# Laying out a position bias with 16 transfers instead of 64 small products

## The chip, the cores and the metric

The kernel runs on one core of a Trainium2 chip. The metric is the device time of one execution in microseconds (us), from the first to the last instruction and what the device adds around it. TensorE is called PE here (PEld is its weight load), VectorE DVE, ScalarE ACT, GpSimd POOL, and SyncE SP, which issues nearly all transfers (DMA).

## What is computed

A two-layer encoder for 256 tokens of width 1024, in float32. Layer 0 projects the normed input, mixes tokens by 12 heads of neighbourhood attention on a 4 x 64 grid beside 4 heads of attention to a memory of 256 rows, projects back and applies a dense SwiGLU. Layer 1 has gated linear attention, again beside memory heads, and a top-2-of-8 expert SwiGLU, which takes two thirds of the time. The change concerns the position bias of the first mixer:

```python
mem_kv = rms_norm(mem, mem_norm) @ w_mem_kv            # first work of the kernel
u = rms_norm(x, even_norm1)
q, k, v, qm = split(u @ even_w_in)                      # (256, 2560)
s = q_row @ k_band * scale + rpb[:, dr, dc]             # rpb: 12 heads x 15 rows x 31 columns
s = where(col_mask, s, -inf)                            # 16 of 64 columns are seen by a query
o = softmax(s) @ v_band
h = x + concat([o, memory_attention(qm, mem_k, mem_v)]) @ even_w_out
```

For two query rows at a time (128 partitions, 64 columns each) the kernel keeps one table `bias` of 128 partitions x 72 x 64: for each of the 12 heads and of 6 row offsets the value of rpb at column offset key minus query, with the column mask added.

## The kernel before

Weights come as half blocks of 1 MB into six places of `raw` ("slots", numbered in the order of use: 0 and 1 are mem_kv, 2 to 11 the five pairs of even_in, then even_out and so on). SP issues them in that order, up to six ahead. Each is cut in two parts, so that products of float32 can run as three passes: ACT rounds the slot to `w_hi` (L541, `high_to`), DVE takes the rest to `w_lo` (L973, `low_to`), and PE multiplies (`mul3`, L1508 to L1510). Every engine's order is written out by hand: `step` on ACT and on DVE says after which half block which copies, exponentials (`exps`, L584), scalings (`probs_scaled`) and low parts (`mixed_low`) stand, and ahead of which cut. So on ACT the cut of slot 6 stands ahead of the exponentials of the first heads, and on DVE the low part of slot 6 stands behind their scaling and ahead of the second `in0_copy` (L1117).

SP issues mem, a first part of the constant table `cst`, the gains, mem_kv's first half, x, mem_kv's second half, then the shift table and four copies of rpb (each 31 partitions x 180 values), the first pair of even_in, the rest of `cst`, the router, the expert slot tables, g_norm, and the other weights.

PE begins with a transpose of the gains, `turn(0)` (the normed memory), the first half of the mem_kv product, `turn(1)` (the normed x), the other half, and then `in0_block(b, half)`, ten half blocks of the input projection, with scores, transposes and value products of the heads between them. `in0_block(2, 0)`, the fifth, uses slot 6.

The bias is made on PE: `bias_products` multiplies shifted 0/1 matrices (cut from the shift table) by rpb, split in two parts, one product of 72 columns for each of 64 key columns (L1633), in groups of seven. `bias_copy` on DVE adds the mask on the way out of PSUM (L1072), ten times. They stand between the half blocks; the bias is used first by `scores_shifted(2)`, some 86 us into the run.

Of the kernel before, what the change touches and what calls it, by code (L numbers as in the profile page):

```python
# [18 lines left out]
ALU = mybir.AluOpType  # L19
# [7 lines left out]
P = 128  # L27
# [10 lines left out]
SHIFT_W = 3 * GRID_W - 1  # L38
DR0 = 5
NDR = 6  # L40
GH, DK, DV = 4, 96, 192
# [51 lines left out]
BIAS_A, BIAS_B, BIAS_GROUPS = 4, 6, -(-GRID_W // 7)  # L93
# [36 lines left out]
def shape_constants(np):  # L130
# [29 lines left out]
    x, dc = np.arange(SHIFT_W)[None, :], np.arange(RPB_C)[:, None]  # L160
    shifts = np.zeros((2, 2, 32, SHIFT_W), np.float32)
    shifts[:, 0, :RPB_C] = x + dc == 78
    shifts[:, 1, :RPB_C] = x + dc == 78 + GRID_W
    shifts = shifts.reshape(P, SHIFT_W)
# [11 lines left out]
def build(nc, col, tables, shifts, x, mem, gains, rpb, gate_aug, g_norm, router, mem_kv, even_in, even_out,  # L176
          even_gate, even_up, even_down, odd_in, odd_out, exp_gate, exp_up, exp_down, out):
    with ExitStack() as ctx:
# [70 lines left out]
        rp_a = take(NA_HEADS * RPB_R).rearrange("p (h r) -> p h r", r=RPB_R)  # L249
        shift = take(SHIFT_W)  # L250
        shift_r = hT_hi[:, 0, 0:SHIFT_W]
        rp_cut = hT_lo[:, 0, 0:NA_HEADS * NDR].rearrange("p (h r) -> p h r", r=NDR)
# [120 lines left out]
        rp_zeroed, rp_parts, bias_mm, bias_ready = sem("rp_zeroed"), sem("rp_parts"), sem("bias_mm"), sem("bias_ready")  # L373
# [44 lines left out]
        def _(sp):  # L418
# [16 lines left out]
            sp.dma_start(gain_rows, gains[0:5, :].rearrange("g (k p) -> (g k) p", p=P)).then_inc(gains_in, 16)  # L435
            put(0, mem_kv.rearrange(kp, p=P)[:, 0:4, :])
            sp.dma_start(h[:], x.rearrange("(t p) d -> p t d", p=P)).then_inc(x_in, 16)
            put(1, mem_kv.rearrange(kp, p=P)[:, 4:8, :])
            sp.dma_start(shift, shifts).then_inc(rpb_in, 16)
            sp.wait_ge(rp_zeroed, 1)  # L440
            for q in range(0, P, 32):
                sp.dma_start(rp_a[q:q + RPB_C], rpb).then_inc(rpb_in, 16)
            halves(S_IN0, even_in, 512 * IN0_BLOCKS[0], 512)
            sp.dma_start(cst[:, EARLY:], tables[:, EARLY:]).then_inc(tables_in, 16)
# [5 lines left out]
                         ).then_inc(row_ids_in, 16)  # L450
            sp.dma_start(gnb, g_norm.partition_broadcast(P)).then_inc(gnorm_in, 16)
            for b in range(1, 5):
                halves(S_IN0 + 2 * b, even_in, 512 * IN0_BLOCKS[b], 512)
# [434 lines left out]
        def _(pool):  # L888
            nc.gpsimd.memset(rp_a, 0.0).then_inc(rp_zeroed, 1)
# [65 lines left out]
        def _(dve):  # L955
# [112 lines left out]
            def bias_copy(g0, g1):  # L1068
                for g in range(g0, g1):
                    n = min(7, GRID_W - 7 * g)  # L1070
                    dve.wait_ge(bias_mm, g + 1)
                    dve.tensor_tensor(  # L1072
                        bias[:, :, 7 * g:7 * g + n],
                        ps[:, 6 + g % 2, 0:72 * n].rearrange("p (c x) -> p x c", c=n),
                        const("col_mask")[:, 7 * g:7 * g + n].unsqueeze(1).broadcast_to([P, 72, n]),
                        ALU.add).then_inc(bias_ready, 1)
# [3 lines left out]
            dve.tensor_copy(gain_of[:], ps[:, 7, 0:5 * KD]).then_inc(gains_ready, 1)  # L1080
            add_eps(0, BY_TOKEN)
# [9 lines left out]
            dve.wait_ge(rpb_in, 5 * 16)  # L1091
            for q in range(0, P, 32):
                r0 = DR0 - q // 32 % 2
                dve.tensor_copy(rp_cut[q:q + 32], rp_a[q:q + 32, :, r0:r0 + NDR]).then_inc(rp_parts, 1)
            dve.tensor_copy(shift_r, shift).then_inc(rp_parts, 1)
            for q in (64, 96):
                r0 = DR0 - q // 32 % 2
                dve.wait_ge(rp_parts, q // 32 + 1)
                dve.tensor_tensor(rp_cut[q:q + 32], rp_a[q:q + 32, :, r0:r0 + NDR], rp_cut[q:q + 32].bitcast(F32),
                                  ALU.subtract).then_inc(rp_parts, 1)  # L1100
# [1054 lines left out]
```

## Time and profile before

| | |
|---|---|
| median of 3 runs | 1459.97 us (1457.96 to 1464.78) |
| profiled execution | 1463.06 us, span 1460.9 us |
| mean granted clock of TensorE | 0.988 |
| busy of the span | PE 97%, PEld 81%, DVE 79%, ACT 68%, POOL 5% |
| DMA over the span | 301 GB/s |

The span runs from the first instruction to the last, and the execution's time has 2.2 us around it. A busy PE is not PE at its peak, since products overlap. Idle time of an engine costs only where a chain of waits runs through it.

### The profile page before, as it was taken

The numbers are of one execution on the slowest core, as the hardware profiler recorded it, in microseconds if no ns is written. First come the engines' busy times: TensorE is split into PE (matmuls) and PEld (weight loads), VectorE is DVE, ScalarE is ACT, GpSimd is POOL, SyncE is SP. The second block draws the span as 40 slices with busy tenths as digits, with TensorE's granted clock in tenths as the row PEclk, the third lists the DMA queues.
The fourth block names the chain that finished last, engine by engine and source line by source line (L and its number), as shares of the span: only waits on it lengthen the run. The fifth ranks groups of instructions, "written<-read, shape, count | busy, mean of one in ns | idle before, by whom it ended". The sixth has DMA issues, their size and how long they took to land.

```text
span 1460.9 us, 19770 instructions
## 1 busy us (share of the span) xinstructions
PE 1414.4 (97%) x7228; PEld 1185.6 (81%) x7228; DVE 1158.9 (79%) x1009; ACT 998.0 (68%) x947; POOL 73.3 (5%) x74
## 2 busy tenths in 40 slices
PE   6999999998999899999999999999999999999994
PEld 6997888888977788888888888888888888888883
DVE  5667766665674788898888888888889888888886
ACT  6455644445743677877787787787787778778774
POOL 0000100000010300100100000000010010000001
PEclk9999999999999999999999999999999999999997
DMA  8634555544444799999999999999999999999983
GB/s 264 221 116 145 177 198 175 200 121 131 152 164 148 281 383 379 351 396 394 373 373 393 376 366 395 383 359 393 383 355 395 392 370 375 391 376 358 395 327 123
DMA packets 203519, 439.97 MB, mean 301 GB/s; under 512 B 11007, under 2 KB 41299, under 8 KB 203476
## 3 DMA queue, kind: packets, MB, share of 16 engines
q1 hardware_dynamic: 200132, 427.85, 80.7%
q0 software_dynamic: 3344, 11.55, 2.8%
q8 instruction: 27, 0.44, 0.1%
q14 instruction: 16, 0.13, 0.0%
HBM read 430.97 MB, written 8.40 MB: 301 GB/s over the span
## 4 chain that ended last, share of the span: by engine, by line
issue 63%; PE 27%; DVE 3%; POOL 3%; ACT 2%; DMA 1%; POOLq 0%; SPq 0%; DVEq 0%; ACTq 0%
PE ps L1790 6%; PE ps L1508 5%; PE ps L1510 5%; PE ps L1509 5%; PE ps L1792 3%; POOL mhalf L941 1%; DVE w_lo L973 1%; POOL h_rows L949 1%; ACT w_hi L541 1%; PE ps L1977 1%; POOL arena L943 1%; DMA raw<-mem_kv 1%; POOL slots L932 0%; PE ps L1633 0%; PE ps L1597 0%
## 5 line engine op out<-in xcount | busy, mean ns | idle before, releaser
L1463 DVE TENSOR_TENSOR w_lo<-raw,w_hi 128x2048 fp32r<-128x2048 f32 (+1 forms) x224 | 442.5, 1985 | 66.1 <-ACT w_hi L844 63.8
L844 ACT ACTIVATE w_hi<-raw 128x2048 fp32r<-128x2048 f32 (+1 forms) x224 | 372.3, 1672 | 109.4 <-PE ps L1510 109.3
L1508 PE MATMUL ps<-w_hi,xt_both 128*128 128x512 f32 (+2 forms) x1048 | 407.0, 388 | 4.0 <-DVE xt_both L1334 1.5
L1510 PE MATMUL ps<-w_hi,xt_both 128*128 128x512 f32 (+2 forms) x1048 | 400.3, 382 | 0.0
L1509 PE MATMUL ps<-w_lo,xt_both 128*128 128x512 f32 (+2 forms) x1048 | 399.6, 381 | 0.0
L1463 DVE TENSOR_TENSOR w_lo<-arena,w_hi 128x2048 fp32r<-128x2048 f32 x144 | 294.7, 2051 | 23.0 <-ACT w_hi L844 22.5
L844 ACT ACTIVATE w_hi<-arena 128x2048 fp32r<-128x2048 f32 x144 | 248.7, 1727 | 78.6 <-PE ps L1510 78.6
L1508 PEld LDWEIGHTS ps<-w_hi,xt_both 128*128 128x128 f32 x1048 | 197.0, 188 | 45.2 <-DVE w_lo L1463 6.1
L1510 PEld LDWEIGHTS ps<-w_hi,xt_both 128*128 128x128 f32 x1048 | 196.9, 188 | 37.7
L1509 PEld LDWEIGHTS ps<-w_lo,xt_both 128*128 128x128 f32 x1048 | 197.1, 188 | 34.6
L1508 PE MATMUL ps<-w_hi,hT_hi 128*128 128x512 f32 x560 | 219.2, 391 | 0.0
L1510 PE MATMUL ps<-w_hi,hT_lo 128*128 128x512 f32 x560 | 218.2, 390 | 0.0
L1509 PE MATMUL ps<-w_lo,hT_hi 128*128 128x512 f32 x560 | 218.0, 389 | 0.0
L973 DVE TENSOR_TENSOR w_lo<-raw,w_hi 128x2048 fp32r<-128x2048 f32 (+2 forms) x70 | 151.6, 2171 | 58.5 <-ACT w_hi L541 58.5
L541 ACT ACTIVATE w_hi<-raw 128x2048 fp32r<-128x2048 f32 (+2 forms) x70 | 127.2, 1819 | 46.5 <-PE ps L1510 41.8
L1790 PE MATMUL ps<-xt_both,w_hi 128*128 128x512 f32 x352 | 125.1, 399 | 0.9 <-DVE xt_both L1014 0.8
L1510 PEld LDWEIGHTS ps<-w_hi,hT_lo 128*128 128x128 f32 x560 | 105.1, 188 | 22.3
L1508 PEld LDWEIGHTS ps<-w_hi,hT_hi 128*128 128x128 f32 x560 | 105.1, 188 | 21.7
L1509 PEld LDWEIGHTS ps<-w_lo,hT_hi 128*128 128x128 f32 x560 | 105.2, 188 | 21.3
L1792 PE MATMUL ps<-xt_both,w_lo 128*128 128x256 f32 x352 | 98.8, 281 | 0.0
L1790 PEld LDWEIGHTS ps<-xt_both,w_hi 128*128 128x128 f32 x352 | 66.1, 188 | 17.8 <-issue 1.1
L1792 PEld LDWEIGHTS ps<-xt_both,w_lo 128*128 128x128 f32 x352 | 66.5, 189 | 0.4
(253 smaller groups left out, 1246.7 us busy)
## 6 DMA issues: line engine op xcount, KB each, us to landing
raw<-exp_gate SPq DMA_DIRECT2D x74, 1024.0 KB, 6.7
raw<-exp_up SPq DMA_DIRECT2D x49, 1024.0 KB, 8.2
arena<-exp_down SPq DMA_DIRECT2D x48, 1024.0 KB, 6.5
arena<-exp_up SPq DMA_DIRECT2D x40, 1024.0 KB, 8.1
raw<-exp_down SPq DMA_DIRECT2D x40, 1024.0 KB, 7.6
arena<-exp_gate SPq DMA_DIRECT2D x24, 1024.0 KB, 8.2
raw<-exp_up SPq DMA_DIRECT2D x32, 512.0 KB, 5.6
raw<-even_gate SPq DMA_DIRECT2D x11, 1024.0 KB, 5.3
```

Source lines behind the costliest of these rows:

```text
L541: act.activation(w_hi[:, n % CUT, 0:w], raw[:, n % RAW, 0:w], ACT.Copy).then_inc(hi_ready, 1)
L844: ins = act.activation(w_hi[:, n % CUT, at:at + src.shape[1]], src, ACT.Copy)
L941: pool.tensor_tensor(mhalf[:, 4:5], mhalf[:, 0:1], mhalf[:, 1:2], ALU.add).then_inc(pool_turn, 1)
L943: nc.gpsimd.indirect_dma_start(gx_rows, None, xn_rows[:, :], bass.IndirectOffsetOnAxis(ap=row_of[:, 0:1], axis=0)).then_inc(rows_in, 16)
L949: nc.gpsimd.indirect_dma_start(h_rows[:, :], bass.IndirectOffsetOnAxis(ap=row_to[:, 0:1], axis=0), y_rows, None, compute_op=ALU.add).then_ ...
L973: dve.tensor_tensor(w_lo[:, n % CUT, 0:w], raw[:, n % RAW, 0:w], w_hi[:, n % CUT, 0:w].bitcast(F32), ALU.subtract).then_inc(lo_ready, 1)
L1463: ins = dve.tensor_tensor(w_lo[:, n % CUT, cols], src, w_hi[:, n % CUT, cols].bitcast(F32), ALU.subtract)
L1508: pe.matmul(dst, a[0], b[0], start=start, stop=False, skip_group_check=shared)
L1509: pe.matmul(dst, a[0], b[1], start=False, stop=False, skip_group_check=shared)
L1510: return pe.matmul(dst, a[1], b[0], start=False, stop=stop, skip_group_check=shared)
L1790: pe.matmul(dst, whi, xt_both[:, k], start=(k == 0), stop=False, skip_group_check=True)
L1792: ins = pe.matmul(dst[:, T:2 * T], wlo, xt_hi[:, k], start=False, stop=(k == KD - 1), skip_group_check=True)
```

## The change

The products, the shift table and the masked copies go. Instead rpb is loaded in two cuts of six rows (`rp_a`), turned on PE (two transposes), and copied by DVE into the middle of rows of 127 zeros (`rp_wide`, 72 rows for each of two query rows). SP writes these rows to device memory, each eight times (`rp_rows`, 2 x 72 x 8 rows of 127). Since a query one column further needs the row shifted by one, a transfer with a step of 127 values from copy to copy of 128 reads eight queries' windows: 16 transfers, each to eight partitions and 72 x 64 values, fill `bias`. DVE then adds the mask in place, four heads at a time. In SP's queue the loads of rpb stand ahead of mem_kv, and the 16 transfers behind the second pair of even_in and ahead of g_norm and the third pair.

```diff
--- before.py
+++ after.py
...
-SHIFT_W = 3 * GRID_W - 1
+RP_W = 2 * GRID_W - 1
+RP_AT = GRID_W - 1 - RPB_C // 2
+RP_COPIES = 8
 DR0 = 5
 NDR = 6
+RP_ROWS = NA_HEADS * NDR
...
-BIAS_A, BIAS_B, BIAS_GROUPS = 4, 6, -(-GRID_W // 7)
+BIAS_HEADS = ((8, 12), (0, 4), (4, 8))
...
-    x, dc = np.arange(SHIFT_W)[None, :], np.arange(RPB_C)[:, None]
-    shifts = np.zeros((2, 2, 32, SHIFT_W), np.float32)
-    shifts[:, 0, :RPB_C] = x + dc == 78
-    shifts[:, 1, :RPB_C] = x + dc == 78 + GRID_W
-    shifts = shifts.reshape(P, SHIFT_W)
+    shifts = np.zeros((P, 2 * RP_W), np.float32)
...
-        rp_a = take(NA_HEADS * RPB_R).rearrange("p (h r) -> p h r", r=RPB_R)
-        shift = take(SHIFT_W)
-        shift_r = hT_hi[:, 0, 0:SHIFT_W]
-        rp_cut = hT_lo[:, 0, 0:NA_HEADS * NDR].rearrange("p (h r) -> p h r", r=NDR)
+        rp_a = take(2 * RP_ROWS).rearrange("p (b h r) -> p b h r", b=2, r=NDR)
+        rp_wide = gain[0:RP_ROWS, 0:2 * RP_W].rearrange("p (b x) -> p b x", b=2)
+        rp_rows = nc.dram_tensor("rp_rows", (2, RP_ROWS, RP_COPIES, RP_W + 1), F32, kind="Internal")
...
@@ -433,14 +432,17 @@
             sp.dma_start(mem_sb, mem.rearrange("(t p) d -> p t d", p=P)).then_inc(mem_in, 16)
             sp.dma_start(cst[:, 0:EARLY], tables[:, 0:EARLY]).then_inc(early_in, 16)
             sp.dma_start(gain_rows, gains[0:5, :].rearrange("g (k p) -> (g k) p", p=P)).then_inc(gains_in, 16)
+            for b in range(2):
+                sp.dma_start(rp_a[0:RPB_C, b], rpb[:, :, DR0 - b:DR0 - b + NDR]).then_inc(rpb_in, 16)
+            sp.dma_start(rp_wide, shifts[0:RP_ROWS, :].rearrange("p (b x) -> p b x", b=2)).then_inc(rpb_in, 16)
             put(0, mem_kv.rearrange(kp, p=P)[:, 0:4, :])
             sp.dma_start(h[:], x.rearrange("(t p) d -> p t d", p=P)).then_inc(x_in, 16)
             put(1, mem_kv.rearrange(kp, p=P)[:, 4:8, :])
-            sp.dma_start(shift, shifts).then_inc(rpb_in, 16)
-            sp.wait_ge(rp_zeroed, 1)
-            for q in range(0, P, 32):
-                sp.dma_start(rp_a[q:q + RPB_C], rpb).then_inc(rpb_in, 16)
             halves(S_IN0, even_in, 512 * IN0_BLOCKS[0], 512)
+            sp.wait_ge(rp_ready, 2)
+            for a in range(2):
+                sp.dma_start(rp_rows.ap()[a, :, :, 0:RP_W],
+                             rp_wide[:, a].unsqueeze(1).broadcast_to([RP_ROWS, RP_COPIES, RP_W])).then_inc(rp_kept, 16)
             sp.dma_start(cst[:, EARLY:], tables[:, EARLY:]).then_inc(tables_in, 16)
             sp.dma_start(rt_sb[:], router.rearrange(kp, p=P)).then_inc(router_in, 16)
             at_unused, at_ids = col["unused"][0], col["row_ids"][0]
@@ -448,8 +450,19 @@
                          ).then_inc(slots_cleared, 16)
             sp.dma_start(slot_pair[:].rearrange("p j t w -> p (j t w)"), tables[:, at_ids:at_ids + 4 * TT]
                          ).then_inc(row_ids_in, 16)
+            halves(S_IN0 + 2, even_in, 512 * IN0_BLOCKS[1], 512)
+            sp.wait_ge(rp_kept, 32)
+            sp.wait_ge(gains_turned, 1)
+            sp.wait_ge(xn_ready[TT - 1], 2)
+            for a in range(2):
+                for c in range(0, GRID_W, RP_COPIES):
+                    at = GRID_W * a + c
+                    sp.dma_start(bias[at:at + RP_COPIES],
+                                 bass.AP(rp_rows, RP_ROWS * RP_COPIES * (RP_W + 1) * a + GRID_W - 1 - c,
+                                         [[RP_W, RP_COPIES], [RP_COPIES * (RP_W + 1), RP_ROWS], [1, GRID_W]])
+                                 ).then_inc(bias_in, 16)
             sp.dma_start(gnb, g_norm.partition_broadcast(P)).then_inc(gnorm_in, 16)
-            for b in range(1, 5):
+            for b in range(2, 5):
                 halves(S_IN0 + 2 * b, even_in, 512 * IN0_BLOCKS[b], 512)
             for j, (c, half) in enumerate(OUT0_BLOCKS):
                 put(S_OUT0 + j, even_out.rearrange(kp, p=P)[:, 4 * half:4 * half + 4, 512 * c:512 * (c + 1)])
...
-            nc.gpsimd.memset(rp_a, 0.0).then_inc(rp_zeroed, 1)
...
-            def bias_copy(g0, g1):
-                for g in range(g0, g1):
-                    n = min(7, GRID_W - 7 * g)
-                    dve.wait_ge(bias_mm, g + 1)
-                    dve.tensor_tensor(
-                        bias[:, :, 7 * g:7 * g + n],
-                        ps[:, 6 + g % 2, 0:72 * n].rearrange("p (c x) -> p x c", c=n),
-                        const("col_mask")[:, 7 * g:7 * g + n].unsqueeze(1).broadcast_to([P, 72, n]),
-                        ALU.add).then_inc(bias_ready, 1)
+            def bias_masked(g):
+                rows = slice(NDR * BIAS_HEADS[g][0], NDR * BIAS_HEADS[g][1])
+                dve.wait_ge(bias_in, 16 * 2 * GRID_W // RP_COPIES)
+                dve.tensor_tensor(bias[:, rows, :], bias[:, rows, :],
+                                  const("col_mask").unsqueeze(1).broadcast_to([P, NDR * 4, GRID_W]),
+                                  ALU.add).then_inc(bias_ready, 1)
 
 
             dve.wait_ge(gains_turned, 1)
             dve.tensor_copy(gain_of[:], ps[:, 7, 0:5 * KD]).then_inc(gains_ready, 1)
+            dve.wait_ge(rp_turned, 1)
+            for b in range(2):
+                dve.tensor_copy(rp_wide[:, b, RP_AT:RP_AT + RPB_C], ps[0:RP_ROWS, 5, 32 * b:32 * b + RPB_C]
+                                ).then_inc(rp_ready, 1)
...
-            dve.wait_ge(rpb_in, 5 * 16)
-            for q in range(0, P, 32):
-                r0 = DR0 - q // 32 % 2
...
                 low_to(done + CUT - (1 if done < S_IN0 + 9 else 0))
 
             low_to(S_IN0 + 1)
-            bias_copy(0, 2)
             step(S_IN0)
             step(S_IN0 + 1, copies=0)
-            bias_copy(2, 4)
-            bias_copy(4, 6)
             step(S_IN0 + 2, scored=0)
             in0_copy(1)
-            bias_copy(6, 7)
             step(S_IN0 + 3, scored=1)
-            bias_copy(7, 8)
+            bias_masked(0)
             step(S_IN0 + 4, mixed=0)
+            bias_masked(1)
             step(S_IN0 + 5, copies=2, mixed=1)
-            bias_copy(8, BIAS_GROUPS)
+            bias_masked(2)
             dve.wait_ge(router_in, 16)
             dve.tensor_tensor(rt_gained[:], rt_sb[:], gain_of[:, 4 * KD:5 * KD].unsqueeze(2).broadcast_to([P, KD, E]),
                               ALU.mult).then_inc(rt_ready, 1)
-            dve.wait_ge(bias_ready, BIAS_GROUPS)
+            dve.wait_ge(bias_ready, len(BIAS_HEADS))
...
-            def bias_products(g0, g1):
-                for g in range(g0, g1):
-                    if g >= 2:
-                        pe.wait_ge(bias_ready, g - 1)
-                    for cc in range(min(7, GRID_W - 7 * g)):
-                        c = 7 * g + cc
-                        ins = pe.matmul(ps[:, 6 + g % 2, 72 * cc:72 * cc + 72], shift_r[:, 63 - c:191 - c], rp_cut,
-                                        start=True, stop=True)
-                    ins.then_inc(bias_mm, 1)
...
             pe.transpose(ps[:, 7, 0:5 * KD], gain_rows, ident[0:5 * KD, 0:5 * KD]).then_inc(gains_turned, 1)
+            pe.wait_ge(rpb_in, 48)
+            for b in range(2):
+                ins = pe.transpose(ps[0:RP_ROWS, 5, 32 * b:32 * b + RPB_C], rp_a[0:RPB_C, b].rearrange("p h r -> p (h r)"),
+                                   ident[0:RPB_C, 0:RPB_C])
+            ins.then_inc(rp_turned, 1)
             turn(0)
             kv = ([(ps[:, 4 + i, 0:T], "by feature", all_t, slice(P * i, P * (i + 1))) for i in range(2)]
                   + [(ps[:, 6 + t, 0:256], "by token", tok[t], slice(256, 512)) for t in range(TT)])
+            pe.wait_ge(rp_ready, 2)
             project(0, kv, fresh=norm_halves(0), halves=range(1), left=memory_of)
...
             in0_block(0, 0)
             pe.wait_ge(kv_copied_v, 1)
-            pe.wait_ge(rp_parts, 7)
-            bias_products(0, 2)
             in0_block(0, 1)
-            bias_products(2, 4)
             in0_block(1, 0)
-            bias_products(4, 6)
             pe.wait_ge(kv_copied_a, 2)
             scores(0)
             in0_block(1, 1)
-            bias_products(6, 7)
             turn_probs(0, 0)
             scores(1)
             turn_probs(0, 1)
             in0_block(2, 0)
             heads_out(0)
             turn_probs(1, 0)
-            bias_products(7, 8)
             turn_probs(1, 1)
             in0_block(2, 1)
             heads_out(1)
-            bias_products(8, BIAS_GROUPS)
             in0_block(3, 0)
             scores(2)
...
```

## Rows read from the trace of the kernel before

**Rows 1.** Windows by stage: length, busy us and instructions per engine, granted clock, DMA share, GB/s.
```profile
15.70:62.40 46.70, 46.63 (x380) 45.45 (x381) 29.79 (x47) 24.54 (x39) 1.06 (x2) 1.00 0.76 251
62.40:110.00 47.60, 47.53 (x386) 43.05 (x385) 32.68 (x60) 26.56 (x52) 0.00 (x0) 1.00 0.36 121
...
480.00:1461.00 981.00, 957.91 (x4362) 790.45 (x4362) 859.14 (x601) 746.63 (x577) 56.16 (x44) 0.99 0.99 364
```

**Rows 2.** Chain that ended last, first 60 us: start, length, what.
```profile
2.19 7.55 DMA raw<-mem_kv
9.77 1.92 ACT w_hi L541
...
13.92 3.22 DVE memT L1014 x8
...
36.33 1.49 PE ps L1633 x14
```

**Rows 3.** SP's queue in order of time: start, length, issue.
```profile
0.74 0.44 SPq L433 DMA_DIRECT2D arena<-mem  x1
...
2.19 0.41 SPq L423 DMA_DIRECT2D raw<-mem_kv  x1
...
4.33 8.87 SPq L442 DMA_DIRECT2D arena<-rpb  x4
...
17.57 4.34 SPq L447 DMA_DIRECT2D slots<-tables  x1
```

**Rows 4.** DMA from 14.9 to 15.4 us: packets, then the queue's share of 16 engines.
```profile
DMA packets 14, 0.01 MB, mean 20 GB/s; under 512 B 0, under 2 KB 14, under 8 KB 14
...
q1 hardware_dynamic: 14, 0.01, 6.8%
```

**Rows 5.** DMA from 22.5 to 24 us.
```profile
DMA packets 2244, 0.19 MB, mean 128 GB/s; under 512 B 2190, under 2 KB 2190, under 8 KB 2244
...
q1 hardware_dynamic: 2244, 0.19, 107.4%
```

**Rows 6.** DMA from 32 to 46 us.
```profile
DMA packets 2750, 5.47 MB, mean 391 GB/s; under 512 B 85, under 2 KB 85, under 8 KB 2749
```

**Rows 7.** DMA issues of the first 90 us: count, size, median us from issue to landing.
```profile
raw<-even_out SPq DMA_DIRECT2D x4, 1024.0 KB, 5.0
...
arena<-mem SPq DMA_DIRECT2D x1, 1024.0 KB, 5.3
```

**Rows 8.** PE in order of time: start, length, line, operation, tiles.
```profile
16.07 0.41 PE L1509 MATMUL ps<-memT,w_hi 128*128 128x256 f32 x1
16.28 0.41 PE L1510 MATMUL ps<-memT,w_lo 128*128 128x256 f32 x1
...
62.03 0.36 PE L1508 MATMUL ps<-xt_both,w_hi 128*128 128x256 f32 x1
62.23 0.28 PE L1509 MATMUL ps<-xt_both,w_hi 128*128 128x256 f32 x1
62.35 0.28 PE L1510 MATMUL ps<-xt_both,w_lo 128*128 128x256 f32 x1
```

**Rows 9.** ACT in order of time.
```profile
54.25 0.48 ACT L584 ACTIVATE arena<-ps,stat 128x256 f32<-128x256 f32 x1 [8.18 <-DVE stat L1035]
...
56.07 1.92 ACT L541 ACTIVATE w_hi<-raw 128x2048 fp32r<-128x2048 f32 x1
```

**Rows 10.** DVE by line, first 110 us: count, busy us, mean ns, idle before.
```profile
L973 DVE TENSOR_TENSOR w_lo<-raw,w_hi 128x2048 fp32r<-128x2048 f32 x13 | 29.6, 2283 | 5.8 <-ACT w_hi L541 5.8
L1072 DVE TENSOR_TENSOR arena<-ps,cst 128x504 f32<-128x504 f32 (+1 forms) x10 | 6.2, 640 | 9.4 <-PE ps L1633 9.1
L1045 DVE TENSOR_SCALAR arena<-arena,stat 128x256 f32<-128x256 f32 x20 | 6.2, 350 | 0.4
...
L1117 DVE COPY arena<-ps 128x512 f32<-128x512 f32 x2 | 1.4, 692 | 3.5 <-PE ps L1510 3.5
```

**Rows 11.** DVE in order of time, an addition of 1536 columns.
```profile
402.94 1.76 DVE L1269 TENSOR_TENSOR arena<-arena,gain 128x1536 f32<-128x1536 f32 x1 [0.44 <-ACT arena L730]
```

More of the change, by code:

```diff
@@ L372, in build @@
         kv_copied_a, kv_copied_v = sem("kv_copied_a"), sem("kv_copied_v")
-        rp_zeroed, rp_parts, bias_mm, bias_ready = sem("rp_zeroed"), sem("rp_parts"), sem("bias_mm"), sem("bias_ready")
+        rp_turned, rp_ready, rp_kept, bias_in, bias_ready = (
+            sem("rp_turned"), sem("rp_ready"), sem("rp_kept"), sem("bias_in"), sem("bias_ready"))
         in0_copied_a, in0_copied_v = sem("in0_copied_a"), sem("in0_copied_v")
@@ L1090, in _ @@
             low_to(3)
-            dve.wait_ge(rpb_in, 5 * 16)
-            for q in range(0, P, 32):
-                r0 = DR0 - q // 32 % 2
[L1094 to L1100, printed above, removed]
             dve.wait_ge(early_in, 16)
@@ L1725, in _ @@
             pe.wait_ge(in0_copied_v, 5)
-            pe.wait_ge(bias_ready, BIAS_GROUPS)
             pe.wait_ge(mix_lo, 4)
```

## The prediction, made before the changed kernel ran

> **What bounds the kernel now.** I read the windows by stage first [rows 1], because the bias is made in the first 110 us and the rest of the run never sees it. From 15.7 to 110 us PE is busy 94.16 of 94.30 us: there PE sets the pace, and what is taken off PE, or makes it wait, moves everything behind it. DVE and ACT have room (29.79 and 24.54 of 46.70 us). From 480 us on PE, and the DMA engines at a share of 0.99, are full, so a delay at 110 us is not won back later; I carry it to the end one for one.
>
> Next the chain of waits of the first 60 us [rows 2]. It begins in SP's queue: three issues, then the first block of mem_kv, issued at 2.19 us and landed 7.55 us later. ACT's cut of it (9.77), DVE's low halves of the normed memory (13.92) and PE's products follow; 6 us after the landing, at 15.7, PE begins its unbroken work. The 64 bias products stand in this chain themselves, 14 in 1.49 us.
>
> Then SP's own order [rows 3]. Most issues take 0.4 to 0.6 us, but the four of rpb took 8.87 us and that of the slot table 4.34. So an issue is held while a queue is full, and everything after it in SP's order is held too. The DMA rows say why rpb is slow [rows 4]: in 14.9 to 15.4 us only its pieces move, 14 of 720 bytes, at 20 GB/s and 6.8% of 16 engines, which is one engine's worth (391 GB/s over 16 is 24). A transfer to 31 partitions runs on one engine, 6.8% x 16 x 0.5 us / 14 = 39 ns a piece. Pieces of 8 and 32 bytes, spread over all engines, take 107.4% x 16 x 1.5 us / 2244 = 11.5 ns each [rows 5]. Whole blocks go at 391 GB/s, 2.7 us for 1 MB [rows 6].
>
> **What is removed.** 64 products at 1.49/14 = 0.106 us: 6.8 us of PE's chain [rows 2]; 5.2 of it lie before the fifth half block of the input projection, which PE starts at 62.0 [rows 8], 1.6 after. DVE loses ten masked copies, 6.2 us [rows 10], and gets three additions in place of 1536 columns each; the nearest row, two SBUF operands of 1536 columns, took 1.76 us [rows 11]. 5.3 us instead of 6.2 on an engine that is a third idle: nothing either way. They wait for bias_in, but stand behind cuts of weights that SP issues after the bias, so the cut waits first. POOL's memset, its first work and long before its next, and the small cuts of rpb on DVE were off the chain.
>
> **What is added at the front.** Two loads of rpb, cut to six of 15 rows, are moved ahead of mem_kv, x and the second mem_kv block. The slice makes them 31 x 12 pieces of 24 bytes each, 744 in all, again to 31 partitions and so on one engine. The bounds for a piece are 11.5 ns [rows 5] and 39 ns [rows 4]; 24 bytes are nearest to the former, so 744 x 11.5 = 8.6 us (39 ns would make it 29). That engine has its part of mem (issued at 0.74, landed 5.3 us later [rows 3, 7]) and two small loads to do first, until about 5.3 by my estimate, so it is through at 13.9 us. SP is held meanwhile, as in [rows 3], so mem_kv is issued at about 13.0. A block on an idle queue lands 5.0 us after its issue, as even_out's do [rows 7]: 18.0 against 9.74 before. That is 8.3 us on the head of the chain. Everything that follows in SP's order (x, mem_kv, the first even_in blocks) keeps its distance to it. The two turns on PE, the two DVE copies into rp_wide and the waits around them lie before this landing: rpb and rp_wide are in by about 16, and the memory's norm, now queued on DVE behind the copies, takes some 5 us of small steps that end near the time when ACT has cut mem_kv (20). So no more for them.
>
> The Trainium skill (DMA: Bandwidth & Descriptors, "Why a DMA increments its semaphore by 16 and not by 1") says that the number of engines is the largest one up to 16 that divides the outermost size of both sides. For 31 that is 1, and the trace agrees (20 GB/s). It speaks against this change: it would give 8 for a tile of eight partitions.
>
> **What is added in the middle.** After the first even_in blocks SP waits for rp_ready (long met), writes 1152 rows of 508 bytes to device memory, issues the small tables and the third and fourth even_in half blocks, waits for the written rows, and issues 16 transfers of 8 partitions x 72 runs of 256 bytes: 9216 runs. Only then come g_norm and the even_in blocks of the third pair, so that pair waits for the whole bias.
>
> When does the bias start to move? mem_kv's data are through at 17.0 (13.9, rp_wide's share 0.3, and 2.7), 1.0 before they land; x, mem_kv and two even_in halves are 4 x 2.7 us: 27.8. The rows of 508 bytes, 31 ns each on the line between 11.5 and 39 ns, some 96 to an engine: 3 us. The rest of the table (400 KB) 1.0, router and slots (2,700 tiny pieces) 1.9, two halves of even_in 5.4: 39.4 us, with a little for held issues.
>
> How long does it take? For eight partitions I take eight engines, one each, 1152 runs to an engine. No row shows such a transfer; the ends are those of a piece, 11.5 ns (13 us in all) and 39 ns (45 us). On the line between them 256 bytes cost 20.8 ns: 24 us. I add 2 for held issues between transfers, so 26: the bias is in at 65.4. The next even_in half, behind g_norm's small load, lands at 65.4 + 0.1 + 2.7 + 1.0 = 69.2; before, ACT had cut it before the exponentials at 54.25 [rows 9].
>
> Who waits? In ACT's order that cut (1.92 us) stands ahead of the exponentials of the first memory heads, which take from 54.25 to the next cut at 56.07, 1.9 us [rows 9]; DVE then scales the second head (a reciprocal and two of 0.35, with starts 0.9), makes the low part (2.28) and copies the second block (0.69) [rows 10], and PE may start its fifth half block: 69.2 + 7.7 = 76.9. Without that, it would be there at 62.0 + 8.3 - 5.2 = 65.1. PE stands 11.8 us. The rule of it: the stall is the time of the bias transfers less 14.2 us.
>
> Long stands cost a little more: after the idle stretch before 15.7 PE's first products come every 0.21 us, later ones every 0.12 [rows 8], about 1 us for a dozen.
>
> **The sum:** 8.3 - 6.8 + 11.8 + 1.0 = +14.3 us. The profiled execution took 1463.06 us (span 1460.9 and 2.2 around it), so it would be at 1477; it was 3.1 over the median of the three runs, and I forecast against the median: 1459.97 + 14.3 = 1474.
>
> **Rivals.**
> *The bias writes crowd each other.* Eight neighbouring partitions are written by eight engines at once. If neighbours share a way into SBUF, say two such ways for the eight, each as fast as one engine (24.4 GB/s), the 2.36 MB take 48 us, the stall 34 and the sum is +37: 1497. Against it: no row shows engines slowing one another. For it: in no row do so few partitions receive so much. 0.30. The Trainium skill (SBUF — State Buffer, "Door 1: The DMA port swizzle") has just such a map: eight neighbours reach two of 16 ports, of 27 GB/s each; by it 43 us, a stall of 29 and 1492. No run here shows it.
>
> *The bias is hidden.* At up to 14 us (12 ns a run) nothing waits for it, and 8.3 - 6.8 = +1.5 is left: 1461 to 1464. The tiny pieces of [rows 5] speak for it, their size against it. 0.14.
>
> *Not slower: the front loads spread.* If the 24-byte pieces went over all 16 engines, they would take 0.6 us, three more issues 1.3, and with a bias under 14 us the sum is -4.9: 1455. It decides from a front of under 6.8 us. rpb's one engine [rows 4] speaks against it. 0.05.
>
> *The front is far dearer.* It decides if a 24-byte piece costs what one of 720 does: at 39 ns mem_kv is 29 us late: +35, with the middle as in the forecast, 1495. 0.06.
>
> **How the numbers follow.** The forecast has 0.45: front 7 to 11 us, bias 18 to 31 us, so 1465 to 1483 as its own range. Below 1463 lie the fast rival and half of the hidden one, about 0.11; above 1500 the crowded or dear front's upper side, about 0.09. So 1463 to 1500. By 0.5% of 1460 (7.3 us), about what a measurement of this kernel can tell from no change: slower is nearly all of the forecast, the crowded and the dear front, 0.77; within it the hidden case, the low edge of the forecast and most of the spread front, 0.20; faster 0.03, since 6.8 us is all that there is to gain.
>
> **What would show it.** In the profile after: mem_kv's landing at 17 to 20 us and the first two rpb issues long on SP; PE's unbroken work beginning at 23 to 25; no products of 72 columns; a stretch of low GB/s of over 20 us after 39; ACT waiting for even_in at its cut of the third pair, and PE standing before its fifth half block. I am wrong if mem_kv lands by 12 us, if the 16 transfers are in within 14 us, or if PE wins the delay back before 140 us.

## The result, and the profile after

The changed kernel took 1488.29 us (median of 3 runs, 1485.31 to 1494.0) against 1459.97: ratio 1.0204, interval 1.0185 to 1.0222. It is slower, inside the range, but by 28 us where the forecast had 14. The profiled execution took 1485.31 us, with a span of 1483.2: 22.3 more than the span before. It is the fastest of its three runs, and the one before lay 3.1 us above its median, so the two profiles show 22 of the 28 us. The ratios of the experiments are each against runs of the kernel before from the same session, whose medians lie between 1459.55 and 1460.86 us.

SP's queue in order of time (start, length, issue), which answers to [rows 3]:
```profile
2.21 5.01 SPq L436 DMA_DIRECT2D arena<-rpb  x2
7.26 2.61 SPq L437 DMA_DIRECT2D gain<-shifts  x1
9.92 0.41 SPq L422 DMA_DIRECT2D raw<-mem_kv  x1
...
30.50 40.13 SPq L460 DMA_DIRECT2D arena<-rp_rows  x16
70.68 1.60 SPq L464 DMA_DIRECT2D gain<-g_norm  x1
72.33 8.91 SPq L422 DMA_DIRECT2D raw<-even_in  x6
```
Two delays can be read off. mem_kv is issued at 9.92 instead of 2.19, behind two loads of rpb and the zeros for rp_wide. And SP is held for 40.13 us over the 16 bias transfers, so that the third pair of even_in blocks is issued at 72.33.

What that does to ACT and PE, by their waits up to 130 us (line, releaser: us in total, times, longest):
```profile
ACT w_hi L554 <- DMA raw<-even_in: 34.3, 2, 29.6
...
ACT w_hi L554 <- DMA raw<-mem_kv: 7.3, 1, 7.3
```
```profile
PE ps L1611 <- DVE arena L1057: 20.2, 1, 20.2
...
PE ps L1508 <- DVE memT L1026: 4.4, 1, 4.4
...
PE ps L1508 <- ACT arena L639: 0.8, 1, 0.8
PE ps L1611 <- ACT arena L606: 0.8, 1, 0.8
```
ACT stands 29.6 us at the cut of the third pair. The exponentials of the first memory heads are queued behind that cut; PE's turn of them (L1611) waits 20.2 us for DVE, which scales them. PE in order of time shows where, and what a stand costs afterwards (to be compared with [rows 8]):
```profile
21.59 0.55 PE L1508 MATMUL ps<-memT,w_hi 128*128 128x256 f32 x1 [4.36 <-DVE memT L1026]
...
83.08 1.11 PE L1611 MATMUL ps<-cst,arena 128*128 128x128 f32 x4 [20.18 <-DVE arena L1057]
...
87.25 0.41 PE L1509 MATMUL ps<-xt_both,w_hi 128*128 128x256 f32 x1
87.47 0.41 PE L1510 MATMUL ps<-xt_both,w_lo 128*128 128x256 f32 x1
...
89.62 0.28 PE L1510 MATMUL ps<-xt_both,w_lo 128*128 128x256 f32 x1
```
Until about 89 us products follow each other every 0.21 us, later every 0.12. The windows (columns as in [rows 1]) put the granted clock beside it:
```profile
60.00:84.00 24.00, 3.83 (x29) 3.41 (x27) 1.64 (x7) 4.65 (x10) 0.00 (x0) 0.61 0.77 197
38.90:74.10 35.20, 23.17 (x189) 22.28 (x188) 6.65 (x6) 3.67 (x3) 0.00 (x0) 0.87 0.68 76
83.00:90.00 7.00, 6.92 (x34) 5.77 (x35) 5.82 (x13) 5.57 (x14) 0.00 (x0) 0.57 1.05 387
```
In 60 to 84 us PE works 3.83 of 24 us. Behind that stand the clock is at the lower of its two levels (1.2 instead of 2.4 GHz) until about 89 us, hence the 0.57 of the third window. The second window holds the bias transfers. The DMA view of it:
```profile
DMA packets 9536, 2.69 MB, mean 76 GB/s; under 512 B 9342, under 2 KB 9401, under 8 KB 9535
```
All but some 20 of the 9216 pieces of 256 bytes start in these 35.2 us, at 76 GB/s, a fifth of what whole blocks reach [rows 6]. The same view of the first part of it, 40 to 46 us, is slower still:
```profile
DMA packets 986, 0.29 MB, mean 48 GB/s; under 512 B 964, under 2 KB 964, under 8 KB 986
```

### The profile page after: what moved, and what is told of

It reads as the page before. It is cut to its first block, busy times and chain, and to the rows that moved or that the text cites. A ratio compares the mean times of both kernels' runs of the same rounds, so it can differ in the third digit from the quotient of the medians.

```text
span 1483.2 us, 19649 instructions
## 1 busy us (share of the span) xinstructions
PE 1409.1 (95%) x7166; PEld 1180.3 (80%) x7166; DVE 1156.7 (78%) x997; ACT 997.4 (67%) x947; POOL 72.8 (5%) x73
## 4 chain that ended last, share of the span: by engine, by line
issue 62%; PE 24%; SPq 5%; POOL 3%; DVE 3%; ACT 2%; DMA 1%; POOLq 0%; DVEq 0%; ACTq 0%
PE ps L1778 6%; PE ps L1508 4%; PE ps L1510 4%; PE ps L1509 4%; PE ps L1780 3%; SPq L460 3%; POOL mhalf L953 1%; POOL h_rows L961 1%; PE ps L1965 1%; DVE w_lo L985 1%; POOL arena L955 1%; POOL slots L944 0%; DMA raw<-even_in 0%; ACT w_hi L554 0%; PE ps L1597 0%
## 5 line engine op out<-in xcount | busy, mean ns | idle before, releaser
L1508 PE MATMUL ps<-w_hi,xt_both 128*128 128x512 f32 (+2 forms) x1048 | 406.8, 388 | 4.0 <-DVE xt_both L1334 1.5
L1463 DVE TENSOR_TENSOR w_lo<-arena,w_hi 128x2048 fp32r<-128x2048 f32 x144 | 294.8, 2052 | 22.8 <-ACT w_hi L857 22.4
L1508 PEld LDWEIGHTS ps<-w_hi,xt_both 128*128 128x128 f32 x1048 | 197.0, 188 | 45.2 <-DVE w_lo L1463 6.0
L1509 PEld LDWEIGHTS ps<-w_lo,xt_both 128*128 128x128 f32 x1048 | 197.2, 188 | 34.6
L1508 PE MATMUL ps<-w_hi,hT_hi 128*128 128x512 f32 x560 | 219.2, 391 | 0.0
L1510 PEld LDWEIGHTS ps<-w_hi,hT_lo 128*128 128x128 f32 x560 | 105.1, 188 | 22.3
L1508 PEld LDWEIGHTS ps<-w_hi,hT_hi 128*128 128x128 f32 x560 | 105.2, 188 | 21.7
```

What stands on the lines that cost most here:

```text
L1463: ins = dve.tensor_tensor(w_lo[:, n % CUT, cols], src, w_hi[:, n % CUT, cols].bitcast(F32), ALU.subtract)
L1508: pe.matmul(dst, a[0], b[0], start=start, stop=False, skip_group_check=shared)
L1509: pe.matmul(dst, a[0], b[1], start=False, stop=False, skip_group_check=shared)
L1510: return pe.matmul(dst, a[1], b[0], start=False, stop=stop, skip_group_check=shared)
```

## The experiments

Three questions were put. What sets the 35 us: the place in SBUF (theory A: neighbouring partitions share a way in), the place in device memory (B: rows 4096 bytes apart), or the compute engines (C)? Are front, products and stall the whole of the loss? Can the change be placed so that it pays?

**1. e1_step4: partitions four apart.** Same bytes and pieces; a transfer's eight partitions lie at a step of four.
```diff
-                for c in range(0, GRID_W, RP_COPIES):
+                for c in (0, 1, 2, 3, 32, 33, 34, 35):
-                    sp.dma_start(bias[at:at + RP_COPIES],
+                    sp.dma_start(bias[at:at + 4 * RP_COPIES - 3:4],
...
-                                         [[RP_W, RP_COPIES], ...
+                                         [[RP_W + 1 - 4, RP_COPIES], ...
```


> Each of the 16 transfers goes to eight partitions four apart instead of eight neighbours; runs, bytes, source rows and eight engines stay. In the changed kernel the 9216 runs took 35 us, at first 57 ns a run on each engine and at the end 20. Theory A, neighbouring partitions crowd a shared way into SBUF: some 20 ns a run throughout, 23 us in all, 12 us off the stall and 2 off the slow clock behind it: about 1475 us. Theory B, reads 4096 bytes apart crowd in device memory: no change, 1488. Theory C, PE, ACT and DVE slow the transfers while they work: no change, 1488.

Measured: 1468.3 us, ratio 1.0057 (1.0041 to 1.0074). DMA, 38.8 to 57.4 us:
```profile
DMA packets 9515, 2.66 MB, mean 143 GB/s; under 512 B 9350, under 2 KB 9392, under 8 KB 9514
```
The same pieces in 18.6 us, and PE's wait at L1611 is 5.8 us instead of 20.2. Rows, bytes and pieces are the same, and PE, ACT and DVE work beside the transfers as before; only the partitions of a transfer differ, and with them the place in its row at which each piece starts. So theory C falls, and theory A holds unless that place matters (experiment 6 speaks against it); 20 of the 28 us go with it.

**2. e2_pitch: rows in device memory 4256 bytes apart**, not 4096 (`RP_PITCH = RP_COPIES * (RP_W + 1) + 40` elements).

> The rows in device memory lie 4256 bytes apart instead of 4096; neighbouring partitions as in the changed kernel. Theory A (crowded writes): no change, 1488 us, transfers 35 us. Theory B (reads 4096 bytes apart crowd): transfers about 23 us and about 1475 us. Theory C: no change.

Measured: 1491.98 us, ratio 1.0251 (1.0182 to 1.0319); the pieces took 40.4 us (40.5 to 80.9), PE waited 26.7. No gain: B falls.

**3. e3_zero: the 16 transfers left out.** The position bias is missing; POOL fills the tile with zeros instead, all else stays.
```diff
-            for a in range(2):
-                for c in range(0, GRID_W, RP_COPIES):
-                    sp.dma_start(bias[at:at + RP_COPIES], ...).then_inc(bias_in, 16)
+            nc.gpsimd.memset(bias, 0.0).then_inc(bias_in, 16 * 2 * GRID_W // RP_COPIES)
```


> The 16 transfers are left out and POOL fills the bias with zeros, so the position bias is missing and only the mask is added; front, rows in device memory and additions stay. If the loss of the middle is the third pair of even_in waiting behind the 16 transfers, it goes whole: PE stands nowhere before the fifth half block, 20 us of stall and 3 of slow clock go, and what is left is the front (5.9 us later, 1.4 of slow products) less 6.9 us of products: about 1463 us, within 0.5% of before. If the loss is elsewhere (the written rows, the additions), it stays over 1475.

Measured: 1461.4 us, ratio 1.0013 (1.0003 to 1.0023), no wait at L1611. So the transfers are worth 27 of the 28 us, and front and products together about +1.4.

**4. e4_front: rpb in one load.** Whole rows of 720 bytes, cut by DVE.
```diff
-            for b in range(2):
-                sp.dma_start(rp_a[0:RPB_C, b], rpb[:, :, DR0 - b:DR0 - b + NDR]).then_inc(rpb_in, 16)
+            sp.dma_start(rp_all[0:RPB_C], rpb).then_inc(rpb_in, 16)
...
+            for b in range(2):
+                dve.tensor_copy(rp_a[0:RPB_C, b], rp_all[0:RPB_C, :, DR0 - b:DR0 - b + NDR]).then_inc(rp_cut, 1)
```


> rpb comes in one transfer of 31 runs of 720 bytes and DVE cuts the two sets of six rows; all else as in the changed kernel. If the 744 runs of 24 bytes on one engine make the front late, mem_kv lands 2 to 3 us later than before the change instead of 5.9, and PE begins at 18 to 19 instead of 21.6. If the end moves with it one for one: about 1484.5. If the later wait for the 16 transfers swallows it (its end set by something that does not move with the front): 1488.

Measured: 1487.67 us (1481.14 to 1498.26), ratio 1.0173 (1.0135 to 1.0212). The profiled execution is the slowest, 1498.26. PE begins at 17.58 instead of 21.59, as meant, but the same 16 transfers took 50 us here; DMA, 35.3 to 85.3 us, and PE's wait:
```profile
DMA packets 9730, 2.95 MB, mean 59 GB/s; under 512 B 9372, under 2 KB 9492, under 8 KB 9729
```
```profile
PE ps L1614 <- DVE arena L1057: 34.6, 1, 34.6
```
The 4 us at the front are there and the time doesn't show them. The transfers themselves are those of the change, and took 50 us in this profile and 35 in that one. The four executions here spread over 17 us; with the same front and partitions four apart (experiment 7) eight executions spread over 4.6 us (1462.46 to 1467.01). So it is the crowded transfers that vary, by more than the front is worth.

**5. and 6. e5_step2 and e6_step16: how many ways?** As e1_step4, with steps of 2 and 16. In the second, partitions 64 to 127 get rows of others; amount and pieces stay.
```diff
-                    sp.dma_start(bias[at:at + RP_COPIES],
+                    sp.dma_start(bias[at:at + 2 * RP_COPIES - 1:2],
...
```
```diff
-                    sp.dma_start(bias[at:at + RP_COPIES],
+                sp.dma_start(bias[c:c + 113:16],
...
```


> Position bias complete, only the partitions of a transfer lie two apart instead of next to each other, so that eight of them spread over 16 neighbours. If four neighbours share one way into SBUF (the theory that the first two experiments left standing), eight partitions now reach four ways, two engines to a way. A way carried 23.5 GB/s in the front experiment's run (9216 runs of 256 bytes in 50 us over two ways), so four carry 94 GB/s: 25 us for the 16 transfers, a stall of PE of 25 - 14.2 = 11 us, and 1473 to 1475 us. Rival, only partitions that touch each other hinder one another: as in the step-of-four run, 18.6 us, a stall of 5 to 6 us and 1468 us. Rival, the compute engines slow the transfers: 35 to 50 us as in the changed kernel, 1488 us.

> Leaves out the order of the bias rows: partitions 64 to 127 get rows that belong to others; the amount and the size of the pieces stay. The eight partitions of a transfer lie 16 apart. If the way into SBUF is given by a map in which a partition shares its way with its three neighbours and with the four partitions 32 further on, these eight reach four ways, two engines to a way, as with a step of two: 25 us, 1473 to 1475. Rival, only near neighbours share a way: eight ways, 18.6 us as with a step of four, 1468.

Measured: 1479.16 us, ratio 1.0132 (1.0112 to 1.0152), and 1477.95, ratio 1.0118 (1.0099 to 1.0137). DMA of the step of two, 41 to 69.3 us, then of the step of 16, 40.3 to 69.1 us:
```profile
DMA packets 9573, 2.71 MB, mean 96 GB/s; under 512 B 9354, under 2 KB 9438, under 8 KB 9572
```
```profile
DMA packets 9556, 2.70 MB, mean 94 GB/s; under 512 B 9350, under 2 KB 9419, under 8 KB 9555
```
28.3 and 28.8 us, between neighbours and a step of four; I had expected 25 us and 1473 to 1475. That both agree is the point: partitions at a step of 16 are no neighbours and are as slow as at a step of two. So nearness isn't all: some partitions further apart share a way as well. Which ones these two runs don't tell, but it isn't those 16 apart, which stand together in every transfer of e1_step4. And the place in the row isn't what made e1_step4 fast: from partition to partition the starts of the pieces lie 508 bytes apart in the change, 504 in e5_step2, 496 in e1_step4 and 512 in e6_step16, and the last of these is as slow as the second. The Trainium skill (SBUF — State Buffer, "Door 1: The DMA port swizzle") gives such a map: four neighbours and the four 32 further on have one port. By it eight partitions reach two ports side by side, four at a step of two or 16, eight at a step of four. The runs agree with it in order: 35 to 50, 28 and 18 us. That it is the partitions 32 apart which share a way is the page's statement; no run here tries it by itself.

**7. e7_front_step4: both remedies**, the edits of e4_front and e1_step4.

> Both single remedies together: position table loaded in one transfer of whole rows and cut by VectorE, and transfers of eight partitions four apart. If front and stall are separate terms, the front gives the 3.5 to 4 us by which PE began earlier in the front experiment and the stall stays at about 5.8 us, since the blocks before the transfers come earlier too: 1468.3 - 4 = 1464 (1463 to 1466). Rival, the front's delay was hidden behind the stall, or is given back by a longer stall: 1468 again, with PE beginning at 17.6 us and a stall of 9 to 10 us.

Measured: 1464.84 us, ratio 1.0031 (1.0019 to 1.0043). With the crowding gone the front's 3.5 us show: 1468.3 to 1464.8.

**8. e8_sixteen: 16 partitions to a transfer**, loads behind mem_kv.
```diff
-RP_COPIES = 8
+RP_COPIES = 16
...
             put(0, mem_kv.rearrange(kp, p=P)[:, 0:4, :])
+            sp.dma_start(rp_all[0:RPB_C], rpb).then_inc(rpb_in, 16)
+            sp.dma_start(rp_wide, shifts[0:RP_ROWS, :].rearrange("p (b x) -> p b x", b=2)).then_inc(rpb_in, 16)
...
-                for c in range(0, GRID_W, RP_COPIES):
+                for c in range(4):
...
```


> Position table loaded in one transfer issued behind the first mem_kv block, 16 copies instead of 8, eight transfers of 16 partitions four apart (64 partitions reached by each). If the two causes found (the loads ahead of mem_kv, and too few ways into SBUF) are all that the change costs, mem_kv is cut at about 10 us as before, the transfers are through 16 engines and eight ways: 2.36 MB at 8 x 23.5 GB/s = 12.5 us, under the 14.2 us at which PE begins to wait, and only the saving of 6.8 us of products is left, less about 1 us of small waits: 1453 to 1456, ratio 0.996. Rival, something else costs too (the doubled rows written to device memory, the held issues, a slower clock at the start): a stall stays, and the time is 1460 or more.

Measured: 1465.83 us, ratio 1.0042 (1.0025 to 1.0059). The expectation failed: the transfers took as long as with eight partitions. DMA, 37.2 to 55.6 us:
```profile
DMA packets 9634, 2.81 MB, mean 153 GB/s; under 512 B 9355, under 2 KB 9455, under 8 KB 9633
...
q1 hardware_dynamic: 9633, 2.80, 114.5%
```
18.4 us at a share of 114.5% of 16 engines, against 61.0% in e1_step4: twice the engines, each piece nearly twice as long. PE still waited 5.0 us. The front wasn't free either: ACT cuts mem_kv at 10.41 us, as expected, but PE begins at 18.54 instead of 15.72, since DVE stands for rpb and the zeros, which now come behind mem_kv, before it gets to the memory's norm:
```profile
10.83 0.29 DVE L1092 COPY arena<-arena 31x72 f32<-31x72 f32 x2 [4.07 <-DMA gain<-shifts]
```

**9. e9_behind: only the order changed.** The neighbours as in the change, but issued behind the fourth pair of even_in.
```diff
+            for b in range(2, 4):
+                halves(S_IN0 + 2 * b, even_in, 512 * IN0_BLOCKS[b], 512)
             sp.wait_ge(rp_kept, 32)
...
-            for b in range(2, 5):
+            for b in range(4, 5):
                 halves(S_IN0 + 2 * b, even_in, 512 * IN0_BLOCKS[b], 512)
```


> Position bias complete and the transfers as in the changed kernel (eight neighbours each); only their place in SP's order moves, from ahead of the third pair of even_in blocks to behind the fourth. If PE's stall comes of the even_in blocks that are queued behind the transfers, ACT's cut of the third pair isn't late any more and the 20 us wait ahead of PE's turn of the first exponentials is gone. The transfers start about 5 us later and take 35 to 50 us, so they end at 80 to 95 us; VectorE wants the bias for its first addition at about 73 us, so it may be held 7 to 22 us there, and what stands behind on it (the cuts of the fourth pair) reaches PE only after the slack of the blocks between: 1462 to 1476, with 1468 as the middle. Rival, the transfers slow all other DMA or the compute engines wherever they stand: no gain, 1485 or more.

Measured: 1473.8 us, ratio 1.0095 (1.0079 to 1.011). The waits of DVE and of PE up to 130 us:
```profile
DVE arena L1085 <- DMA arena<-rp_rows: 17.1, 1, 17.1
```
```profile
PE ps L1624 <- DVE hT_lo L1066: 10.3, 1, 10.3
```
The 20.2 us ahead of the turn are gone, with transfers that took 35.3 us (50.6 to 85.9), as in the change. So the stall came of what is queued behind them on SP. In its place DVE waits 17.1 us for the bias itself, ahead of its first addition, and PE gets 10.3 of that, with 2.4 more behind it; the time is inside the 1462 to 1476 that were expected.

**10. e10_all_three: one load, step of four, and behind the fourth pair** (the edits of e4_front, e1_step4 and e9_behind).

> Position table in one transfer, transfers of eight partitions four apart, and these behind the fourth pair of even_in blocks. The transfers take 18 us from about 42 us, are through at about 60 and VectorE wants them at 67 or later, so nothing waits for them. What is left is the saving of 6.8 us of products, less 1 us by which PE begins later than before and up to 1.4 us of slow products: 1455 to 1457, faster than the kernel before by 0.2 to 0.4%. Rival, as after the run with 16 partitions: a cost that was not found yet (the slower clock at the start, more traffic) keeps it at 1460 or above.

Measured: 1456.89 us (median of 11 runs) against 1459.55: ratio 0.9979 (0.9968 to 0.9991), faster than both kernels. In its windows the stretch in which the changed kernel stood is full:
```profile
60.00:84.00 24.00, 23.22 (x190) 21.18 (x189) 16.90 (x21) 10.39 (x17) 0.00 (x0) 1.00 0.89 295
83.00:90.00 7.00, 7.00 (x60) 6.74 (x60) 6.22 (x13) 4.90 (x11) 0.00 (x0) 1.00 0.22 81
```
and these are PE's waits up to 130 us:
```profile
PE ps L1513 <- DVE memT L1028: 4.0, 1, 4.0
...
PE ps L1513 <- ACT arena L641: 0.8, 1, 0.8
PE ps L1616 <- ACT arena L608: 0.8, 1, 0.8
```
PE reaches the third group of scores at 81.98 us instead of 84.56, 2.6 us earlier.

**11. e11_sixteen_pitch: e8_sixteen with rows 8352 bytes apart**, not 8192.

> The run with 16 partitions to a transfer took 18.4 us for the bias, no less than eight partitions did, 33 ns for a run of 256 bytes on each engine in place of 18. Here the rows in device memory lie 8352 bytes apart in place of 8192, nothing else changes. If pieces that are read 8192 bytes apart hinder one another in device memory once 16 engines read them, a run takes 18 to 24 ns again, the transfers 10.5 to 14 us, PE's stall of 5 us is gone and the time is 1460 to 1461. If two engines on one way into SBUF are the reason, all stays: 18 us, 1465.

Measured: 1466.61 us, ratio 1.0048 (1.0033 to 1.0063); 18.2 us for the transfers (38.9 to 57.1), and PE's wait is 5.9. The spacing of the rows isn't what holds 16 engines.

**12. e12_four: 32 transfers of four neighbours**, four engines, by the map one way to a transfer.
```diff
-                for c in range(0, GRID_W, RP_COPIES):
+                for c in range(0, GRID_W, 4):
-                    sp.dma_start(bias[at:at + RP_COPIES],
+                    sp.dma_start(bias[at:at + 4],
...
```


> Position bias complete, but in 32 transfers of four neighbouring partitions each, so four engines and, by the theory, one way into SBUF at a time. If the shared way sets the time, 9216 runs of 256 bytes through one way at 23.5 to 34 GB/s take 69 to 100 us, the stall is 55 to 86 us and the time 1520 to 1550. If only the number of engines and their own pace counted, 2304 runs to an engine at 18 ns are 41 us and the time is that of the changed kernel plus 6 at most, 1488 to 1495. Engines that drift apart, so that two transfers are under way at once, would lie between.

Measured: 1503.06 us, ratio 1.0306 (1.029 to 1.0322); 50.8 us for the pieces (39.0 to 89.8), PE's wait 37.2. Neither 41 nor 69, but between. DMA at the start, 40 to 43 us, and later, 46 to 56 us:
```profile
DMA packets 394, 0.13 MB, mean 43 GB/s; under 512 B 378, under 2 KB 378, under 8 KB 394
```
```profile
DMA packets 1912, 0.48 MB, mean 48 GB/s; under 512 B 1912, under 2 KB 1912, under 8 KB 1912
```
378 / 3 = 126 pieces per us at first, 1912 / 10 = 191 later. That fits engines which drift apart, so that one writes the next transfer's partitions, by another way, while others are still at this one. It was not tried by itself. The whole is 9216 / 50.8 = 181 pieces a us over one way at a time; e4_front with two made 9216 / 50.0 = 184. So the number of ways orders the kernels, but is no price by itself.

All together (time from the first to the last 256-byte piece; the last column is the prediction's rule, the time less 14.2 us):

| kernel | partitions, ways by the map | pieces us | PE's wait us | rule us |
|---|---|---|---|---|
| changed | 8, 2 | 35.2 | 20.2 | 21.0 |
| e2_pitch | 8, 2 | 40.4 | 26.7 | 26.2 |
| e4_front | 8, 2 | 50.0 | 34.6 | 35.8 |
| e12_four | 4, 1 | 50.8 | 37.2 | 36.6 |
| e5_step2 | 8, 4 | 28.3 | 16.5 | 14.1 |
| e6_step16 | 8, 4 | 28.8 | 16.3 | 14.6 |
| e1_step4 | 8, 8 | 18.6 | 5.8 | 4.4 |
| e7_front_step4 | 8, 8 | 18.2 | 6.5 | 4.0 |
| e8_sixteen | 16, 8 | 18.4 | 5.0 | 4.2 |

## Why the prediction was wrong, step by step

**The step that failed** is "How long does it take?", the term of 26 us for the 16 transfers. It took a piece's price from a line between 8- and 720-byte pieces, 20.8 ns, and gave each of eight engines that pace at once, as if they had nothing in common. The pieces took 35.2 us in the changed kernel's profile, and 50.0 in e4_front's with the same 16 transfers. Where the eight have a way each by the map (e1_step4), a piece takes an engine 18.6 us x 8 / 9216 = 16 ns, so the price was, if anything, too high; what was missing is that neighbours share ways into SBUF. That mechanism stood in the prediction as the rival with 0.30, and it is what happened. Its size was not right: its 48 us are 13 more than the change's own profile shows, and near e4_front's; its 1497 is 9 us above the measured 1488.29, as the forecast's 1474 is 14 below. Nor was the size of 43 us that the prediction worked out from the Trainium skill (SBUF — State Buffer, "Door 1: The DMA port swizzle"), with 27 GB/s a port: the page's map agrees with the runs in order, but the 2.36 MB went at 67 GB/s through two ways in the changed kernel and at 47 in e4_front. The argument against it ("no row shows engines slowing one another") was only the lack of a row: in no row of before did a few partitions receive much.

**The stall's rule held.** "The time of the bias transfers less 14.2" comes within 2.5 us of PE's wait in all nine rows of the table, from 18 to 51 us. The path was right too: SP held, third pair late, ACT's cut, the exponentials behind it, DVE, PE. e9_behind shows it: with only the queue's order changed the wait is gone.

**The front** was forecast at +8.3 us, PE beginning at 23 to 25. It began at 21.59: +5.9, as ACT's cut of mem_kv, at 15.64 instead of 9.77. The two rpb issues and the zeros held SP until 9.92, not 13.0; 24-byte pieces cost less than the 11.5 ns taken, as the DMA view of 6 to 10 us shows, in which almost nothing else moves:
```profile
DMA packets 602, 0.01 MB, mean 4 GB/s; under 512 B 602, under 2 KB 602, under 8 KB 602
```
4.0 us / 602 = 6.6 ns. e4_front gets 4.0 of these 5.9 back.

**The products** were forecast at -6.8 and are gone, but they had covered two short waits of PE for ACT, 0.8 us each (L1508 and L1611 in the waits above; before, PE was busy 47.53 of 47.60 us [rows 1]). Net -5.2.

**Slow products** were forecast at 1.0. Those after the first start, at 0.21 us each until 27.5 (before, until 18.4), with a granted clock of 0.50 in 21.6 to 27.5 us, put PE back 1.4 us further by its second turn (30.02 against 22.71: +7.3, with +5.9 at the start). Those after the stall, at a clock of 0.57 in 83 to 90 us, cost 2.7 more: the turn at 83.08 is 23.1 us late (59.97 before), the heads after it at 93.79 are 25.8 (67.96). In e10_all_three, where PE doesn't stand, the clock of these 7 us is 1.00.

**The sum**, by terms: 5.9 - 5.2 + 20.2 + 1.4 + 2.7 = +25.0; the third group of scores starts at 109.50 against 84.56, +24.9. Of the 10.7 us over the forecast's 14.3 the stall has 8.4, the slow products 3.1 and the products 1.6, and the front takes 2.4 off. The span ends only 22.3 later, so 2.6 us are won back. The starts of the same instructions on ACT show where: the changed kernel is 24.8 us behind at 300 us of the kernel before, 24.2 at 387, 22.8 at 471 and 22.6 at 1418. So from 480 us on the delay is carried one for one, as forecast; it shrinks by 2 us between 300 and 480, where the same 1083 products (x1083 in the windows) take 180 us before, at a mean granted clock of 0.95, and 178 after, at 0.97:
```profile
300.00:480.00 180.00, 169.78 (x1083) 146.69 (x1081) 106.55 (x160) 91.86 (x139) 10.13 (x16) 0.95 0.46 153
```
```profile
324.80:502.80 178.00, 167.17 (x1083) 144.71 (x1081) 106.44 (x160) 91.69 (x139) 10.11 (x16) 0.97 0.46 154
```
The largest step lies in the same 12 products behind the same wait (before, then after):
```profile
435.33 2.24 PE L1924 MATMUL ps<-arena 64*96 64x192 f32 x12 [2.08 <-DVE states L1308]
```
```profile
459.48 1.22 PE L1912 MATMUL ps<-arena 64*96 64x192 f32 x12 [2.08 <-DVE states L1308]
```
Whether the change does this or chance did it in these two executions was not tried; the profiled execution before was 3.1 us over its median.

**Other rivals.** The bias was not hidden; with the transfers behind the fourth pair and four apart it is (e10_all_three), and then PE is 2.9 us late at its second turn (25.60 against 22.71), gets 5.2 back, and should be 2.3 ahead at the third scores; it is 2.6. Dear front, spread front: neither, at 6.6 ns for a 24-byte piece instead of 39, and with 602 of the 744 spread over 4 us instead of all through in 0.6.

**Left open:** why the same neighbours take 35 us in one profile and 50 in another. The changed kernel's transfers sped up on the way, from 964 small pieces in 40 to 46 us, 161 a us, to twice that; e4_front's did not. DMA of 60 to 74 us, the change and then e4_front:
```profile
DMA packets 4582, 1.19 MB, mean 85 GB/s; under 512 B 4525, under 2 KB 4577, under 8 KB 4582
```
```profile
DMA packets 2767, 0.70 MB, mean 50 GB/s; under 512 B 2767, under 2 KB 2767, under 8 KB 2767
```
Engines that drift apart in the one and not in the other would do that; it is an argument, not shown. And why 16 engines over eight ways were no faster than eight (18.4 and 18.6 us): not the spacing of the rows; whether it is two engines on each way, a common limit on reading, or something else wasn't tried.

## What to carry to other kernels

Judge a DMA that fills a few partitions by the ways into SBUF that these reach, not by its engines; the runs give the order of such transfers, not a price for a way: the same 9216 pieces took 35 to 50 us to eight neighbours and 18.6 us to eight partitions four apart. Before sizing a slow transfer, look at what stands behind it in its queue: moving these 16 behind two pairs of blocks took 14 us off without making them faster. And a saving of 6.8 us on the engine that sets the pace is only worth having if what replaces it arrives with slack: here -2.7 us at best, once all three placements were right.

## What the runs showed that was not expected

- Eight partitions at a step of 16 are as slow as at a step of two (28.8 and 28.3 us), at a step of four much faster (18.6).
- Sixteen engines moved the same pieces no faster than eight (153 and 143 GB/s), at twice the time for a piece.
- Crowded transfers made the time itself vary: e4_front's runs spread over 1481.14 to 1498.26 us, e10_all_three's over 1454.52 to 1459.61.
- Taking away work from a full engine uncovered two waits of 0.8 us, a quarter of the saving.
